# Bias rows, state stores, retention gain and residual sum of a three-part layer on eight cores

### Which function is being tuned?

```python
mod = (silu(c) @ w_ada + b_ada).reshape(-1, 9, 1024)
hh = rms(x, g_norm[0]) * (1 + mod[1]) + mod[0]
x = x + 0.5 * mod[2] * rms(swiglu(hh, w_ffn1_in, w_ffn1_out), g_norm[1])
hh = rms(x, g_norm[2]) * (1 + mod[4]) + mod[3]
# the mixer: retention forward and backward, in chunks of 128 tokens
scores = (q @ k.T) * dmask
o = scores @ v + (q * q_dec) @ S            # S: 4 heads of 128 x 256
S = S * chunk_dec + (k * k_dec).T @ v       # the final S is an output
r = layernorm(o_fwd + o_bwd, per head) * g_ret
ret_out = (silu(g) * r) @ w_ret_br
sg_out = (gelu(u) * spatial(layernorm(gelu(vs)))) @ w_sg_br
y = (sigmoid(gate_r) * ret_out + sigmoid(gate_s) * sg_out) @ w_out
x = x + mod[5] * rms(y, g_norm[3])
# then the second feed-forward, as the first
```

### What was edited?

The three bias rows of the first normalization are broadcast by matmuls of their own in `setup` and added on VectorE, the shift's product after the scale's. Rows of chunks 8 to 11 of the first block go into RG and SS[0]. The state buffers change every two states, an odd state is written in place, and ScalarE issues the stores. The scaling by g_ret moves from ScalarE's copies of the transposed chunk to the weights, on GpSimd. The residual sum moves from VectorE to GpSimd. The normalized retention output goes into SBUF and not back into PSUM, the gate tile has two buffers, one of two query scalings moves from GpSimd to VectorE. The step list changes: squares (`sq`) become steps of their own, `pre` and `T` of blocks 1 and 2 come one chunk later, and `u` is issued ahead of `sp`.

```diff
     on("setup")
+    for c in range(4):
+        on("sq", 0, c)
     on("ada0")
-    on("ada", 0)
-    on("ada", 1)
-    for c in range(5):
...
-        if c >= 1:
-            on("pre", 1, c - 1)
+        if c >= 2:
+            on("sq", 1, c - 2)
+            on("pre", 1, c - 2)
         on("post", 0, c)
-        if c >= 2:
-            on("T", 1, c - 2)
+        if c >= 3:
+            on("T", 1, c - 3)
...
                 on("q", G, i)
             if first <= i - 2 <= last:
                 on("o", G, i - 2)
+            if i == last + 2:
+                on("vs", G, first)
+            if i <= last:
+                on("qa", G, i)
             if first <= i - 1 <= last:
                 on("kq", G, i - 1)
...
+        RA_ = lambda L, c: RG if L == 0 and c >= 8 else RA
+        RB_ = lambda L, c: SS[0] if L == 0 and c >= 8 else RB
...
+        def S_out(n):
+
+            return SS[(n // 2) % 2]
+
+        def S_in(n):
+            return SS[(n // 2) % 2 if n % 2 or n in (0, 8) else 1 - (n // 2) % 2]
+
+        def S_free(n):
+
+            return [("st_s", n - 3)] if n % 2 == 0 and n not in (0, 2, 8) else []
...
+                for nm, row in (("RG", RG), ("RA", RA), ("RB", RB)):
+                    b, before = banks.take2((nm + "_ps",), (nm + "0",))
+                    for half in range(2):
+                        for w in m.need("pe", ("ld_mod0",), ("onesf",), *before):
+                            pe.wait_ge(*w)
+                        mm(ps[:, b + half, :], onesf, row[0:1, half * 512:(half + 1) * 512], True, True, *([(nm + "_ps",)] if half else []))
...
-                    b, before = banks.take2(("mod_ps", r), (("RB", "RA")[r], 0, 0))
+                for r in (1, 0):
+                    b, before = banks.take2(("mod_ps", r), ("mod_read", r))
                     for q in range(4):
                         nm = ("ada", r, q)
                         w = W(nm)
                         out = ps[:, b + q // 2, (q % 2) * 256:(q % 2) * 256 + 256]
-                        for x in m.need("pe", *before, ("w", nm), ("cT128",)):
-                            pe.wait_ge(*x)
-                        mm(out, onesf, row[0:1, q * 256:(q + 1) * 256], True, False)
                         for k in range(8):
-                            mm(out, cT128[:, k, :], w[:, k * 256:(k + 1) * 256], False, k == 7, *([("mod_ps", r)] if k == 7 and q == 3 else []))
+                            for x in m.need("pe", *before, ("w", nm), ("cT128",)):
...
             def sc(G, cidx):
-                b, before = banks.give(4, 1, ("sc_ps", cidx), ("Pm", cidx))
+                b, before = banks.give(6, 1, ("sc_ps", cidx), ("Pm", cidx))
...
             def o(G, cidx):
-                b, before = banks.give(0, 2, ("o_ps", cidx), ("rg", cidx))
+                b, before = banks.give(0, 2, ("o_ps", cidx), ("normed", cidx))
...
+                for nm, row in (("RG", RG), ("RB", RB)):
+                    for w in m.need("act", (nm + "_ps",)):
+                        a.wait_ge(*w)
+                    a.activation(out=two(row[:]), in_=pair(banks.at((nm + "_ps",))), func=AF.Copy).then_inc(*m.up("act_tile", (nm + "0",)))
...
+            def store(n):
+
+                done, where = (("Sb", 7 - n), (0, 1)) if n < 8 else (("Sf", n - 8), (0, 0)) if n < 16 else (("Sb", 27 - n), (0, 1)) if n < 20 else (("Sf", n - 12), (0, 0))
+                cidx, d = done[1], where[1]
+                for w in m.need("act", done):
+                    a.wait_ge(*w)
+                a.dma_start(out=st_out[cidx // 4, (cidx % 4) // 2, d], in_=S_out(n)[:]).then_inc(*m.up(f"st_s{(n // 2) % 2}", ("st_s", n), step=16))
...
             def UB(cidx):
-                ct = ct_b(cidx)
+                ct, n = ct_b(cidx), n_b(cidx)
+                if n % 2 == 0 and n not in (0, 16):
+                    store(n - 1)
                 for w in m.need("act", before_b(cidx), ("cc",), ("y_ps", 0, 11) if cidx < 8 else ("ret_ps", 7, 1)):
                     a.wait_ge(*w)
-                a.activation(out=Sb_(cidx), in_=SS[n_b(cidx) % 2][:], func=AF.Identity, scale=cc[:, ct:ct + 1]).then_inc(*m.up("act_tile", ("Sbbf", cidx)))
+                a.activation(out=Sb_(cidx), in_=S_in(n)[:], func=AF.Identity, scale=cc[:, ct:ct + 1]).then_inc(*m.up("act_tile", ("Sbbf", cidx)))
...
             def norm(G, cidx):
                 b = banks.at(("o_ps", cidx))
                 for h in range(4):
                     oo = ps[:, b + h // 2, (h % 2) * 256:(h % 2) * 256 + 256]
-                    for w in m.need("act", ("onorm", cidx)):
+                    for w in m.need("act", ("onorm", cidx), ("rg", cidx - 1) if cidx % 8 else ("T_ps", 2, 7) if cidx else ("T_ps", 1, 11)):
                         a.wait_ge(*w)
-                    ins = a.activation(out=oo, in_=oo, func=AF.Identity, scale=rn[:, cidx % 2, h:h + 1], bias=rn[:, cidx % 2, 4 + h:5 + h])
+                    ins = a.activation(out=r_t[:, h * 256:(h + 1) * 256], in_=oo, func=AF.Identity, scale=rn[:, cidx % 2, h:h + 1], bias=rn[:, cidx % 2, 4 + h:5 + h])
                 ins.then_inc(*m.up("act_tile", ("normed", cidx)))
 
             def rgT(G, cidx):
                 src = ps[:, banks.at(("rgT_ps", cidx)), :].bitcast(BF16)
-                for e in range(8):
-                    for w in m.need("act", ("rgT_ps", cidx), ("cols",), ("sg_ps", 7, 1) if G else ("y_ps", 0, 11)):
-                        a.wait_ge(*w)
-                    ins = a.activation(out=rgT_[G][:, e, tok(G, cidx)], in_=src[:, e * 128:(e + 1) * 128], func=AF.Identity, scale=cols[:, e:e + 1])
-                ins.then_inc(*m.up("act_tile", ("rgT", cidx)))
+                for w in m.need("act", ("rgT_ps", cidx), ("sg_ps", 7, 1) if G else ("y_ps", 0, 11)):
+                    a.wait_ge(*w)
+                a.activation(out=rgT_[G][:, :, tok(G, cidx)], in_=src.rearrange("p (e q) -> p e q", q=128), func=AF.Copy).then_inc(*m.up("act_tile", ("rgT", cidx)))
...
             def g(G, cidx):
-                first = cidx == chunks(G)[0]
-                frees = [("rg", cidx - 1)] if not first else [("vn", 7)] if G else [("y_ps", 0, 11)]
-                for w in m.need("act", ("g_ps", cidx), *frees):
-                    a.wait_ge(*w)
-                a.activation(out=two(sgl), in_=pair(banks.at(("g_ps", cidx))), func=AF.Silu).then_inc(*m.up("act_tile", ("sgl", cidx)))
+                free = {0: ("y_ps", 0, 11), 1: ("st_x", 11), 8: ("vn", 6), 9: ("st_x", 19)}.get(cidx, ("rg", cidx - 2))
+                for w in m.need("act", ("g_ps", cidx), free, ("xn", 1, 11) if G == 0 else ("xn", 2, 7)):
+                    a.wait_ge(*w)
+                a.activation(out=two(sgl_[cidx % 2]), in_=pair(banks.at(("g_ps", cidx))), func=AF.Silu).then_inc(*m.up("act_tile", ("sgl", cidx)))
...
+                for w in m.need("dve", ("RA_ps",), ("RG0",)):
+                    v.wait_ge(*w)
+                v.scalar_tensor_tensor(out=two(RA[:]), in0=pair(banks.at(("RA_ps",))), scalar=1.0, in1=two(RG[:]), op0=ALU.add, op1=ALU.mult).then_inc(*m.up("dve_tile", ("RA0",)))
...
             def ada0():
-                for w in m.need("dve", ("mod_ps", 1), ("RG0",)):
-                    v.wait_ge(*w)
-                v.scalar_tensor_tensor(out=two(RA[:]), in0=pair(banks.at(("mod_ps", 1))), scalar=1.0, in1=two(RG[:]), op0=ALU.add, op1=ALU.mult).then_inc(*m.up("dve_tile", ("RA", 0, 0)))
+                for half in range(2):
+                    hs = slice(half * 512, (half + 1) * 512)
+                    for w in m.need("dve", ("mod_ps", 1, half), ("RA0",), t1_by[0]):
+                        v.wait_ge(*w)
+                    v.tensor_tensor(out=t1[:, hs], in0=RG[:, hs], in1=ps[:, banks.at(("mod_ps", 1)) + half, :], op=ALU.mult).then_inc(*m.up("dve_tile", ("gmod", half), *([("mod_read", 1)] if half else [])))
+                    for w in m.need("dve", ("gmod", half)):
+                        v.wait_ge(*w)
+                    v.tensor_tensor(out=RA[:, hs], in0=RA[:, hs], in1=t1[:, hs], op=ALU.add).then_inc(*m.up("dve_tile", ("RA", 0, 0)))
+                for half in range(2):
+                    hs = slice(half * 512, (half + 1) * 512)
+                    for w in m.need("dve", ("mod_ps", 0, half), ("RB0",)):
+                        v.wait_ge(*w)
+                    v.tensor_tensor(out=RB[:, hs], in0=RB[:, hs], in1=ps[:, banks.at(("mod_ps", 0)) + half, :], op=ALU.add).then_inc(*m.up("dve_tile", *([("RB", 0, 0), ("mod_read", 0)] if half else [])))
+                t1_by[0] = ("RA", 0, 0)
...
             def post(L, cidx):
                 n = 36 + L * 12 + cidx
-                x = xb[:, (n - 36) % 4, :]
                 b = banks.at(("y_ps", L, cidx))
                 for w in m.need("dve", ("post_rstd", L, cidx), ("RG", L, cidx // 8), t1_by[0]):
                     v.wait_ge(*w)
                 v.scalar_tensor_tensor(out=two(t1[:]), in0=pair(b), scalar=rst[:, n:n + 1], in1=two(RG[:]), op0=ALU.mult, op1=ALU.mult).then_inc(*m.up("dve_tile", ("y_read", L, cidx)))
```

(149 more changed lines are left out.)

173 lines of the change are left out of this document (83 added, 90 removed).

### Where does the old version spend its time?

The page is one execution under the profiler, slowest core; times in us unless marked ns, Lnnn a source line. Parts: engine busy times, 40 slices in busy tenths (PEclk is TensorE's granted clock), DMA queues, the critical chain, the costliest instruction groups (busy, mean ns, idle before and its releaser), DMA issues.

```text
span 1405.1 us, 17771 instructions; the slowest of 8 cores (1391.4 to 1405.1 us)
## 1 busy us (share of the span) xinstructions
PE 1248.1 (89%) x6329; PEld 588.8 (42%) x6329; DVE 534.3 (38%) x829; ACT 376.5 (27%) x627; POOL 232.0 (17%) x403
## 2 busy tenths in 40 slices
PE   3669999999999868778999986568999999999997
PEld 1334444444444424434444433244444444444443
DVE  3343222212544656736522367246226111111222
ACT  2243111111331424752211144252223111111110
POOL 2211111100112013422000134232112000000000
PEclk9789999999999979989999997779999999999999
DMA  8983899883339961232535437854976523231231
GB/s 168 213 169 54 128 159 167 143 162 83 109 106 191 194 131 35 61 75 47 94 70 90 87 118 172 163 105 78 177 135 150 106 46 60 46 51 46 99 135 75
DMA packets 44123, 158.08 MB, mean 113 GB/s; under 512 B 5683, under 2 KB 5755, under 8 KB 44030
## 3 DMA queue, kind: packets, MB, share of 16 engines
q0 software_dynamic: 26736, 95.56, 40.9%
q1 hardware_dynamic: 17302, 61.39, 14.4%
HBM read 227.25 MB, written 25.24 MB: 180 GB/s over the span
## 4 chain that ended last, share of the span: by engine, by line
PE 72%; DVE 9%; DMA 8%; issue 4%; ACT 4%; POOL 3%; DVEq 0%; SPq 0%; POOLq 0%; ACTq 0%
PE ps L422 71%; DMA st_out<-sb_Sa 3%; DMA st_out<-sb_Sb 2%; DMA sb_W<-w_all 1%; ACT ps L759 1%; DVE sb_bn L974 1%; DVE sb_t L879 1%; DMA sb_U<-small 1%; DVE sb_bn L1007 1%; DVE sb_t L892 1%; POOL sb_rst L1084 1%; DVE sb_xn L883 1%; DVE sb_U L993 1%; ACT sb_U L782 1%; POOL sb_rn L1096 1%
## 5 line engine op out<-in xcount | busy, mean ns | idle before, releaser
L422 PE MATMUL ps<-sb_hT,sb_W 128*128 128x512 bf16 x2688 | 600.5, 383 | 5.1 <-ACT sb_hT L713 5.1
L422 PEld LDWEIGHTS ps<-sb_hT,sb_W 128*128 128x128 bf16 x2688 | 262.9, 99 | 320.1 <-issue 17.5
L422 PE MATMUL ps<-sb_W,sb_U 128*128 128x512 bf16 (+1 forms) x1312 | 292.5, 385 | 8.0 <-DVE sb_t L892 6.5
L906 DVE TENSOR_TENSOR sb_U<-sb_tmp,ps 128x512 bf16<-128x512 f32 x132 | 90.7, 687 | 333.0 <-PE ps L422 332.1
L1074 POOL DMA_DIRECT2D sb_W<-w_all x182 | 97.9, 546 | 667.0 <-PE ps L422 649.9
L422 PE MATMUL ps<-sb_W,sb_hT 128*128 128x512 bf16 x768 | 189.2, 405 | 15.7 <-DVE sb_t L919 4.9
L422 PEld LDWEIGHTS ps<-sb_W,sb_U 128*128 128x128 bf16 x1312 | 130.8, 101 | 164.4 <-issue 20.0
L727 ACT ACTIVATE sb_tmp<-ps 128x512 f32<-128x512 f32 x132 | 78.8, 597 | 349.6 <-PE ps L422 348.0
L422 PEld LDWEIGHTS ps<-sb_W,sb_hT 128*128 128x128 bf16 x768 | 77.5, 103 | 111.4 <-issue 38.1
L892 DVE SCALAR_TENSOR_TENSOR sb_t<-ps,sb_rst,sb_RG 128x1024 f32<-128x1024 f32 x36 | 46.2, 1284 | 156.5 <-POOL sb_rst L1084 152.6
L720 ACT ACTIVATE sb_junk<-ps 128x1024 bf16<-128x1024 f32 x36 | 36.9, 1024 | 191.3 <-PE ps L422 190.8
(11 more groups left out here) (111 smaller groups left out, 731.5 us busy)
## 6 DMA issues: line engine op xcount, KB each, us to landing
sb_W<-w_all POOLq DMA_DIRECT2D x182, 512.0 KB, 10.5
xs<-sb_xb SPq DMA_DIRECT2D x24, 512.0 KB, 2.9
sb_xb<-xs SPq DMA_DIRECT2D x24, 512.0 KB, 4.0
sb_U<-x_in SPq DMA_DIRECT2D x12, 512.0 KB, 22.9
sb_xb<-x_in SPq DMA_DIRECT2D x12, 512.0 KB, 5.0
y_out<-sb_xb SPq DMA_DIRECT2D x12, 512.0 KB, 2.9
st_out<-sb_Sb SPq DMA_DIRECT2D x8, 512.0 KB, 2.6
sb_RG<-rows_s SPq DMA_DIRECT2D x6, 512.0 KB, 12.1
```

The source lines that it names most:

```text
L422: ins = pe.matmul(out, lhsT=lhsT, rhs=rhs, start=start, stop=stop)
L906: v.tensor_tensor(out=hidden[:, j, t * 512:(t + 1) * 512], in0=tmp3[:, i, :], in1=ps[:, banks.at(("b_ps", L, j, t)), :], op=ALU.mult).then ...
```

### How long did it take before?

| | before |
|---|---|
| time, median of 3 (lowest to highest) | 1494.59 us (1405.44 to 1527.91) |
| the profiled execution's own time | 1406.8 us |
| its span, slowest core (all cores) | 1405.1 us (1391.4 to 1405.1) |
| TensorE matmuls busy | 1248.1 us, 89% of the span |
| VectorE, ScalarE, GpSimd busy | 534.3, 376.5, 232.0 us |
| TensorE's wait for the first matmul | 16.3 us |
| its wait for the transposed spatial weights | 6.4 us |
| its waits at `T` for the normalized chunk xn | 28.7 us in 9 |
| its waits for state updates into Sb and into Sa | 18.3 us in 5, 9.0 us in 6 |
| a pair of float32 bias matmuls, 1x256, ahead of each of 8 adaLN products | 1.22 us (the eight bf16 matmuls behind it 1.89 us) |
| TensorE's wait at `T` of chunk 8, for xn behind the second scale row | 6.4 us |
| statistics, normalization and gate product of a chunk in the retention loop (VectorE, ScalarE, VectorE) | 1.34, 1.45, 1.24 us |
| eight scaled copies behind the transposed chunk of the last retention chunk | 2.10 us |
| the residual sum on VectorE, 128x1024 float32 | 1225 ns, 36 times |

### What did the forecast say?

TensorE, busy 1248 of 1405 us, was taken as the bound: only its 157 us idle and low-clock stretches could be won. 20 + 24 + 15 - 1 = 58 us gave 1347 us, range 1315 to 1388 us.

### Did it help?

The kernel now needs 1.5% more time.

The change made the kernel slower: 1424.12 us median (1423.19 to 1428.21, 4 runs). The ratio to the kernel before is 1.015, with a 95% interval of 1.0126 to 1.0174. The median of before given above holds executions in which the cores of one die ran at a lower clock; the others took 1405.44 and 1406.27 us, and all ratios here use such undisturbed executions alone. Timed again on another chip, the ratio was 1.0149 (1.0121 to 1.0177).

A forecast was written before the change was run, and what follows sets the result against it.

The forecast's parts named there:

- the start: From the adaLN product to 122 us: bias matmuls and weight wait into the idle head 12 us, with second scale row 20 us.
- the wait for the second scale row: Between 53 and 122 us: TensorE's wait of 6.4 us goes, since the row gets a buffer of its own.
- Backward states: State updates waiting for stores: three buffers and ScalarE's queue hide most, 12 us in 437 to 535 and 12 near 900.
- Retention: Retention loop, 10.0 us a chunk: gate product leaves, a query scaling moves; 12 us over 12 chunks, single copy 3 us.
- The cost of the sum: Residual sum on GpSimd about 2.3 us, not 1.2: hidden in feed-forward, cancels later normalization's gain between groups, end adds 1 us.
- The other side: Slower GpSimd sum holds the mixer's scratch tile longer (48 us), store waits only move (24 us): 1419 us; no separate chance.
- the chances: Whole kernel: faster by over 2% 0.83, within 2% 0.13, slower 0.04.
- The gain products: Sixteen products of 2.3 us each were to fit GpSimd's idle time.

### Why was the prediction wrong?

The main cause of the slower kernel is the new order of normalization and transposition in the first block. Before, VectorE normalized a chunk one step ahead of its transposition. The change puts both into one step, so that at eight chunks TensorE waits 3.5 us for VectorE and runs its next products at a lower granted clock (0.74 in the stretch, 0.87 before). The stretch grew by 32 us, from 45.2 to 77.3 us. With only this order put back, the ratio went from 1.015 to 0.993; with only this order put into the kernel before, that went to 1.027.

The second cause is the residual sum on GpSimd: with only the sum put back on VectorE, the ratio went from 1.015 to 0.999. Either cost is at least as large as the whole loss, because the rest of the change gains. With both put back the ratio was 0.980, some 29 us faster than before and half of the 58 us forecast, so the gains were also summed too high.

**The step that failed: the start (20 us were forecast, 12 of them for bias matmuls and a wait at the head, the rest for idle time around the wait for the second scale row).** The prediction summed what was removed and put the new step list of the first block at nothing, where `c = 4t + 5 + j` with `pre(c)`, `T(c-1)` became `c = 4t + 4 + j` with `pre(c)`, `T(c)`. The measured cost is 32 us, against a gain of 20 us forecast. Two steps of VectorE, 1.3 and 1.2 us long in the kernel before, now stand between a hidden product and the next transposition, and TensorE has no work to cover them. Of the removals themselves:
- The bias matmuls did leave the way. TensorE then waited 13.5 us for weight loads between the adaLN products (2.90, 3.67, 3.82 and 3.12 us), and still the first transposition started 12.6 us earlier, at 48.8 and not 61.4 us, as forecast. But the first hidden product started only 7.8 us earlier. From the first to the fourth transposition the changed kernel took 15.6 us, the kernel before 10.8 us: two adaLN products, VectorE's reading of them and both normalization steps of a chunk now stand one behind the other. This is read from the timelines; no run changed it.
- The wait for the second scale row was not saved, only hidden behind the lost lead. With the order put back, the row was loaded from 70.9 us on and landed at 102.0 us, and TensorE waited 11.9 us for it. In the kernel before the row landed at 102.1 us, and the wait was 6.4 us.

**Backward states (24 us forecast, 12 in each group).** The mechanism was right: TensorE's waits for state updates fell from 27.3 to 1.4 us. In the second group the stretch from the first retention chunk to the last transposition shortened by 9.3 us. In the first group the time from the first state product to the first retention chunk fell by 8.2 us, from 58.8 to 50.6 us. That gain does not show in the time up to the first retention chunk, 403.8 and 404.8 us, because the work ahead of it grew by 9.2 us. TensorE waited 4.1 us there for VectorE to read an output product, where it had waited 1.5 us in the kernel before, and its next sixteen products took 6.40 us and not 3.61 us. No run separates this, so its cause is open.

A store had also moved into another chain. The initial forward state is now loaded into a buffer that a store must leave first, and the chain of the changed kernel reads:

```profile
535.41 8.36 DMA st_out<-sb_Sa
543.84 12.31 DMA sb_Sa<-s
556.23 1.16 ACT sb_Sfbf L798
```

A wait of 4.4 us of TensorE follows it, and the first chunk of the retention loop takes 17.1 us and not 14.2 us. That ScalarE's queue would help was not shown: the twelve stores from it took 5.4 us to land in the median (2.6 to 17.1 us), where the twelve from SyncE's took 3.0 us before (2.6 to 32.8 us). The Trainium skill, on the page "Trainium Kernel Development and Optimization", section Key Constraints, says that DMAs issued from different engines' queues run on the same 16 DMA engines and that spreading them saves only issue time. Nothing in these traces is against it, and no run changed the queue alone.

**Retention (15 us forecast, 1 us a chunk and 3 us for a single copy in place of eight).** The loop fell from 10.06 to 9.85 us a chunk, 0.2 us and not 1 us. By the timeline, taking the gate product out of one chain let another end last: the bank of the scores is now that of the q product, so TensorE's q product waits 0.64 us for the masked scores in each chunk, and the transposition of k and q waits 0.30 us for VectorE. The single copy took 1.0 us in place of 2.1 us, but the wait before the last transposition of each group grew from 7.7 and 7.4 us to 9.6 us, because GpSimd worked for the hoisted vs product first. The first group's loop lost 4.0 us. Moving the vs product back, on top of the old order, took 6.1 us off it.

**The cost of the sum (1 us forecast).** Its length was right: 2345 ns a time, 2.3 us forecast. That it eats the gain of the later normalization between the groups was right as well: the stretch went from 80.3 to 81.7 us, and to 69.8 us with the sum on VectorE. But this was counted as nothing, when it is 12 us that the change paid; at the end of the kernel it cost 4 us where 1 was forecast, and by the times some 22 us in all.

**The other side and the chances.** The way to a slower kernel that was named had the sum hold the scratch tile 4 us longer in each of 12 chunks (48 us) and store waits that only move (24 us), and it ended at 1419 us. That the measured 1424 us lies close to this is luck: the sum cost some 22 us, TensorE's waits for state updates nearly vanished, and the larger cost, the lost lead, was not seen. A loss of 1.5% falls within the 2% that were given a chance of 0.13. The 0.83 for a gain of over 2% was far too much, since the sum of the terms rested on a stretch whose order had not been followed.

**The gain products** were shorter than forecast, 1.9 and not 2.3 us each, but did not fit GpSimd's idle time without cost, as the last section shows.

### What carries over to other kernels?

When a change rewrites the list of steps of engines that run in order, write out for each loop which engine's step stands ahead of which, before adding up what was removed. Here a normalization of 2.5 us a chunk that was free one step ahead cost 32 us over eight chunks in the same step, 21 us of it as idle time and 11 us as slower matmuls. A load that starts earlier need not land earlier: here 23 us of head start brought 0.2 us while the DMA engines were full, so look at where the load lands. And a step that is moved off a busy engine should be timed where its consumer waits: the sum left VectorE, which was 38% busy, and lengthened the chain from a chunk's output to its next normalization. When a change holds gains and losses, a run that undoes one part says what that part costs and not that it is the only cost: here two parts passed that test.

### What did the runs show of the hardware that was not expected?

VectorE's elementwise products with two inputs in SBUF stretched to the length of a GpSimd product running beside them. The line L1102 (128x512, two inputs in SBUF) took 0.69 us in 21 of 24 places, and 5.99 us beside three gain products (L1197) of GpSimd:

```profile
990.29 0.69 DVE L1102 TENSOR_TENSOR sb_U<-sb_t,sb_tmp 128x512 bf16<-128x512 f32 x1 [0.17 <-DVE sb_t L1099]
...
992.07 5.60 POOL L1197 TENSOR_TENSOR sb_W<-sb_W,sb_cols 128x1024 bf16<-128x1024 bf16 x3
992.24 5.99 DVE L1102 TENSOR_TENSOR sb_U<-sb_t,sb_tmp 128x512 bf16<-128x512 f32 x1 [0.17 <-DVE sb_t L1099]
...
999.90 3.30 PE L461 MATMUL ps<-sb_U,sb_W 128*128 128x512 bf16 x8 [3.29 <-DVE sb_U L1102]
```

It began 0.17 us after them and ended 0.56 us after they did. TensorE waited 3.3 us for it, and its next eight matmuls took 3.30 us, not 1.89. Beside a single gain product at 702.02 us (1.91 us), the same line took 2.30 us, and beside two in a row at 709.90 us, 4.21 us. The Trainium skill, on the page "SBUF — State Buffer", section "Who interferes with whom", says that a VectorE instruction with two SBUF inputs contends with a GpSimd instruction that reads SBUF. Its section "SBUF: two separate sides" says that the one that starts first holds the shared port pair for its whole length while the other blocks. This case's trace agrees in all three places: the VectorE product began behind the first GpSimd product and ends just behind the last. The scaling of k, with 2.40 us beside the residual sum and 0.69 us without it, agrees as well. Another line, L1116, agrees with the first rule but not plainly with the second: in nine of ten places it was recorded 0.1 to 0.3 us ahead of the gain product, and yet took 2.6 to 2.7 us and not 0.69 us and ended some 0.6 us behind it, though the profile's times on GpSimd are rough. VectorE's product ahead of the residual sum, with an input in PSUM, kept its mean of 1.28 us in every kernel. No run took the gain products away, so what they cost the kernel in all is open.

Also open is how the moved sum made the tail 4 us longer. With the sum back on VectorE the tail was 9.2 us again. The sum on GpSimd takes 1.1 us more, and the rest of the growth lies between its end at 1415.3 us and the end of the last store.
